# TensorE's expert loop begins behind the up-products; in the last stage the first sum moves to VectorE, 13 products of constants run on TensorE, and the sample tile takes 128 partitions

### What does this kernel compute?

```python
def _moe_ffn(h, w_router, b_router, w_e1, w_e3, w_e2, w_s1, w_s3, w_s2):
    ...
    def expert_block(args):
        tok, e = args
        return _swiglu(h_pad[tok], w_e1[e], w_e3[e], w_e2[e])

    y = lax.map(expert_block, (slot_tok.reshape(n_blocks, MOE_BLOCK), block_e))
    y = y.reshape(n_slots, d) * slot_gate[:, None].astype(h.dtype)
    routed = jax.ops.segment_sum(y, slot_tok, num_segments=n_tok + 1)[:n_tok]
    return routed + _swiglu(h, w_s1, w_s3, w_s2)
...
    ffn = _moe_ffn(...)
    x = _layer_norm(ALPHA * x + g2 * ffn, p['ln2_g'], p['ln2_b'])
```

### What does the change do?

In the expert phase the up-products of blocks 0 and 1 come ahead of TensorE's loop, and an iteration takes the hidden transposes of b, the row transposes of b + 2, the down-products of b and then the up-products of b + 2. The register loads that say which weights must have landed are made at the head of an iteration, those for block b + 2 too. In the final phase the residual rows of tile 0 are loaded with the gates and gains at the end of the expert phase; tile 0's sum is made by VectorE. TensorE begins with 13 products of constants, of 384 columns each, whose results nobody reads, and sums tiles 1 to 8. The sample tile lies as 128 partitions of 512 columns, each row on two partitions; two products with a matrix that pairs them make its sums over whole rows. Gates, gains and biases are loaded for both layouts.

```diff
@@ -3263,11 +3263,14 @@
                 return [pe.transpose(psum[:, k // 4, k % 4 * P:(k % 4 + 1) * P], hg[j][:, k:D:KD], cst["ident"][:])
                         for k in range(KD)]
 
-            def up(b, trio, par):
+            def landed(b):
                 even = load(pe, T_LAND + b, 16, 16 * FETCHES)
                 odd = load(pe, T_LAND + STEPS + b, 16, 16 * FETCHES)
-                pe.wait_ge(w_land[0], 2 * even)
-                pe.wait_ge(w_land[1], 2 * odd)
+                return even, odd
+
+            def up(b, trio, par, marks):
+                pe.wait_ge(w_land[0], 2 * marks[0])
+                pe.wait_ge(w_land[1], 2 * marks[1])
                 pe.wait_ge(hT_dve, b + 1)
                 pe.wait_ge(hT_act, b + 1)
                 for k in range(KD):
@@ -3278,29 +3281,30 @@
                         if k == KD - 1:
                             mm.then_inc(up_ps, 1)
 
+            first_marks = landed(0)
             pe.wait_ge(hg_land[0], 16)
             first = turn_rows(0)
             first[0].then_inc(hidT_ps, 1)
             first[1].then_inc(dn_ps, LANES)
             first[2].then_inc(up_ps, LANES)
             first[-1].then_inc(hT_ps, 2)
-            up(0, 0, 0)
+            up(0, 0, 0, first_marks)
+            second_marks = landed(1)
             pe.wait_ge(hg_land[1], 16)
             turn_rows(1)[-1].then_inc(hT_ps, 1)
+            up(1, 1 % TRIOS, 1, second_marks)
 
             def body(b, j, turn, n):
                 par = j % 2
-                even = load(pe, T_LAND + b, 16, 16 * FETCHES)
-                odd = load(pe, T_LAND + STEPS + b, 16, 16 * FETCHES)
-
-                with pe.If(b + 1 < n):
-                    up(b + 1, (j + 1) % TRIOS, 1 - par)
+                even, odd = landed(b)
+                after = j + 2
+                marks = landed(b + 2)
+
                 pe.wait_ge(hid_made, b + 1)
                 for k in range(2):
                     mm = pe.transpose(psum[:, 4, k * P:(k + 1) * P], hid[:, k:FE:2], cst["ident"][:])
                 mm.then_inc(hidT_ps, 1)
                 with pe.If(b + 2 < n):
-                    after = j + 2
                     pe.wait_ge(hg_land[after % RING], 16 * (UNROLL // RING) * turn + 16 * (after // RING + 1))
                     turn_rows(after % RING)[-1].then_inc(hT_ps, 1)
                 pe.wait_ge(hidT_made, b + 1)
@@ -3317,32 +3321,40 @@
                                            start=(k == 0), stop=(k == 1))
                             if c == k == 1:
                                 mm.then_inc(dn_ps, 1)
+                with pe.If(b + 2 < n):
+                    up(b + 2, after % TRIOS, par, marks)
 
             blocks(pe, body)
...
+F_LOADS = 3 * 3 + 1
 
 
 def load_final(sp, a, scr, w):
-    for s in range(2):
-        load_rows(sp, w["g2"][0:P if s == 0 else NS, s], scr["mod"], G2, s, w["land"])
-    sp.dma_start(w["lg"][:], a["ln2_g"][0].partition_broadcast(P)).then_inc(w["land"], 16)
-    sp.dma_start(w["lb"][:], a["ln2_b"][0].partition_broadcast(P)).then_inc(w["land"], 16)
+    sp.dma_start(w["x1_first"][:], scr["x1"][0:P]).then_inc(w["land"], 16)
+    for name, whole in (("g2", scr["mod"][0, G2:G2 + D]), ("lg", a["ln2_g"][0]), ("lb", a["ln2_b"][0])):
+        sp.dma_start(w[name][0][:], whole.partition_broadcast(P)).then_inc(w["land"], 16)
+        for c in range(2):
+            own = w[name][1][c * NS:(c + 1) * NS]
+            if name == "g2":
+                part = scr["mod"][1:, G2 + c * HALF:G2 + (c + 1) * HALF].unsqueeze(1).broadcast_to([NB, NT, HALF])
+            else:
+                part = whole[c * HALF:(c + 1) * HALF].partition_broadcast(NS)
+            sp.dma_start(own, part).then_inc(w["land"], 16)
...
+    NTL, WARM = TILES + 1, 13
...
+        def pieces(i, buf, dram, row):
+            if i < TILES:
+                return [(buf, dram[row:row + P])]
+            return [(buf[c * NS:(c + 1) * NS], dram[row:row + NS, c * HALF:(c + 1) * HALF]) for c in range(2)]
...
+                    for dst, src in pieces(i, f[l][:, i, 0:wide(i)], scr["acc"], l * ACC + i * P):
+                        sp.dma_start(dst, src).then_inc(f_land[i], 16)
+                if i >= 1:
+                    for dst, src in pieces(i, x1(i), scr["x1"], i * P):
+                        sp.dma_start(dst, src).then_inc(f_land[i], 16)
...
         def _(pe):
-            for i in range(NTL):
-                n = tile_rows(i)
-                pe.wait_ge(f_land[i], 16 * (LANES + 1))
-                if i >= 4:
+            def summed_rows(i):
+                pe.wait_ge(f_land[i], 16 * (LANES + 1) * (1 + i // TILES))
+                if i >= 5:
                     pe.wait_ge(scaled, i - 3)
-                for c in range(2):
+                for c in range(2 if i < TILES else 1):
                     for l in range(LANES):
-                        mm = pe.matmul(psum[0:n, 2 * (i % 4) + c, :], cst["ident"][0:n, 0:n],
-                                       f[l][0:n, i, c * 512:(c + 1) * 512], start=(l == 0), stop=(l == LANES - 1))
+                        mm = pe.matmul(psum[:, 2 * ((i - 1) % 4) + c, :], cst["ident"][:],
+                                       f[l][:, i, c * 512:(c + 1) * 512], start=(l == 0), stop=(l == LANES - 1))
                 mm.then_inc(summed, 1)
+
+            for c in range(WARM):
+                pe.matmul(psum[:, 7, 0:3 * P], cst["ident"][:], cst["warm"][:], start=True, stop=True)
+            for i in range(1, NTL):
+                summed_rows(i)
+            both = pair[:].rearrange("p a b -> p (a b)")
+            pe.wait_ge(pair_made, 1)
+            pe.wait_ge(x_made, NTL)
+            pe.matmul(psum[:, 0, 0:1], both, st[:, TILES, 0:1], start=True, stop=True).then_inc(mean_ps, 1)
+            pe.wait_ge(stats, 3 * TILES + 2)
+            pe.matmul(psum[:, 0, 1:2], both, st[:, TILES, 2:3], start=True, stop=True).then_inc(var_ps, 1)
...
+                total, square = st[:, i, 0:1], st[:, i, 2:3]
+                if i == TILES:
+                    act.wait_ge(mean_ps, 1)
+                    total, square = psum[:, 0, 0:1], psum[:, 0, 1:2]
+                nc.scalar.activation(st[:, i, 1:2], total, ACT.Copy, scale=-1.0 / D).then_inc(stats, 1)
                 act.wait_ge(stats, 3 * i + 1)
-                nc.scalar.activation(sq[0:n], x1[0:n, i], ACT.Square, bias=st[0:n, i, 1:2],
-                                     accum_out=st[0:n, i, 2:3]).then_inc(stats, 1)
+                nc.scalar.activation(sq[:, 0:wide(i)], x1(i), ACT.Square, bias=st[:, i, 1:2],
+                                     accum_out=st[:, i, 2:3]).then_inc(stats, 1)
                 act.wait_ge(stats, 3 * i + 2)
-                nc.scalar.activation(st[0:n, i, 3:4], st[0:n, i, 2:3], ACT.Sqrt, bias=eps[0:n], scale=1.0 / D
-                                     ).then_inc(root, 1)
+                if i == TILES:
+                    act.wait_ge(var_ps, 1)
+                nc.scalar.activation(st[:, i, 3:4], square, ACT.Sqrt, bias=eps[:], scale=1.0 / D).then_inc(root, 1)
...
             def front(i):
-                n, s = tile_rows(i), i // TILES
-                dve.wait_ge(summed, i + 1)
-                nc.vector.tensor_tensor(f[0][0:n, i], psum[0:n, 2 * (i % 4):2 * (i % 4) + 2, :].rearrange(
-                    "p a b -> p (a b)"), g2[0:n, s], ALU.mult).then_inc(scaled, 1)
+                s = i // TILES
+                at = f[0][:, i, 0:wide(i)]
+                if i == 0:
+                    dve.wait_ge(f_land[0], 16 * LANES)
+                    nc.vector.tensor_tensor(f[1][:, 0], f[0][:, 0], f[1][:, 0], ALU.add).then_inc(first_sum, 1)
+                    dve.wait_ge(first_sum, 1)
+                    both = f[1][:, 0]
+                else:
+                    dve.wait_ge(summed, i)
+                    bank = 2 * ((i - 1) % 4)
+                    both = psum[:, bank:bank + 2, :].rearrange("p a b -> p (a b)") if i < TILES else psum[:, bank, :]
+                nc.vector.tensor_tensor(at, both, g2[s][:], ALU.mult).then_inc(scaled, 1)
                 dve.wait_ge(scaled, i + 1)
-                nc.vector.scalar_tensor_tensor(x1[0:n, i], x1[0:n, i], ALPHA, f[0][0:n, i], ALU.mult,
-                                               ALU.add, accum_out=st[0:n, i, 0:1]).then_inc(x_made, 1)
+                nc.vector.scalar_tensor_tensor(x1(i), x1(i), ALPHA, at, ALU.mult, ALU.add,
+                                               accum_out=st[:, i, 0:1]).then_inc(x_made, 1)
 
             def times_gain(i):
-                n = tile_rows(i)
+                s = i // TILES
                 dve.wait_ge(xhat, i + 1)
-                nc.vector.tensor_tensor(x1[0:n, i], x1[0:n, i], lg[0:n], ALU.mult).then_inc(gain, 1)
+                nc.vector.tensor_tensor(x1(i), x1(i), lg[s][:], ALU.mult).then_inc(gain, 1)
                 dve.wait_ge(gain, i + 1)
-                nc.vector.tensor_tensor(x1[0:n, i], x1[0:n, i], lb[0:n], ALU.add).then_inc(done, 1)
```

(80 more changed lines are left out.)

### What did one profiled run look like?

One profiled execution on the slowest core, in us unless ns is written; L12 is line 12 of the kernel. 1 busy time (PEld: TensorE's weight loads), 2 busy tenths in 40 slices (PEclk: granted clock), 3 DMA queues, 4 the chain that ended last, 5 costly groups with the idle time before them and its releaser, 6 DMA issues. The chain is left out here.

```text
span 2300.5 us, 29570 instructions
## 1 busy us (share of the span) xinstructions
PE 1941.2 (84%) x9053; PEld 998.1 (43%) x9054; DVE 875.8 (38%) x1927; ACT 589.8 (26%) x1192; POOL 442.3 (19%) x799
## 2 busy tenths in 40 slices
PE   4799978963488778878998989999999999999955
PEld 1466666521166555444444543433434334333322
DVE  6210047589778553226556621111111111111107
ACT  2200013137577732232111111111111111111115
POOL 0220000134301110001440012222222222222210
PEclk8799988985598589988998989999999999999987
DMA  9700020001000045550251478879789888998767
GB/s 360 298 0 1 0 60 3 6 30 38 9 1 1 1 169 210 209 175 34 110 217 66 173 307 274 306 224 321 219 319 347 262 274 295 314 330 312 239 202 284
DMA packets 91985, 402.40 MB, mean 175 GB/s; under 512 B 25370, under 2 KB 32282, under 8 KB 62587
## 3 DMA queue, kind: packets, MB, share of 16 engines
q1 hardware_dynamic: 66882, 305.39, 35.1%
q0 software_dynamic: 23392, 91.27, 14.1%
q10 hardware_dynamic: 1632, 4.75, 0.5%
HBM read 355.93 MB, written 63.95 MB: 183 GB/s over the span
## 5 line engine op out<-in xcount | busy, mean ns | idle before, releaser
L3276 PE MATMUL psum<-wx,hT_x 128*64 128x512 f32 x2208 | 495.9, 601 | 41.4 <-DMA wx<-in_w_e 31.3
L3276 PEld LDWEIGHTS psum<-wx,hT_x 128*64 128x64 f32 x2208 | 184.4, 138 | 351.7 <-issue 351.7
L3202 DVE COPY hT_x<-psum 128x512 f32<-128x512 f32 x69 | 47.7, 691 | 552.5 <-PE psum L3263 552.5
L3316 PE MATMUL psum<-wx,hidT_x 128*64 128x512 f32 x1104 | 252.1, 598 | 1.3 <-ACT hidT_x L3219 1.3
L3219 ACT COPY hidT_x<-psum 128x256 f32<-128x256 f32 x69 | 25.7, 372 | 495.9 <-PE psum L3300 495.9
L3316 PEld LDWEIGHTS psum<-wx,hidT_x 128*64 128x64 f32 x1104 | 73.1, 136 | 128.0 <-issue 118.2
L3253 DVE TENSOR_SCALAR y_x<-psum,slot_gate 128x512 f32<-128x512 f32 x69 | 51.8, 751 | 194.8 <-PE psum L3316 180.8
L3191 POOL DMA_INDIRECT scr_acc<-y_x,add_idx x69 | 110.8, 1606 | 38.9 <-issue 38.9
L2494 PE MATMUL psum<-wx 128*128 128x512 f32 x256 | 112.8, 600 | 1.4 <-PEq L2115 1.4
L3226 ACT ACTIVATE y_x<-psum,slot_gate 128x512 f32<-128x512 f32 x69 | 47.4, 687 | 222.4 <-PE psum L3316 206.3
L1781 PE MATMUL psum<-vk,pT 128*128 128x64 f32 x576 | 84.1, 298 | 8.7 <-ACT pT L1657 8.6
(11 more groups left out here) (725 smaller groups left out, 3156.7 us busy)
## 6 DMA issues: line engine op xcount, KB each, us to landing
wx<-in_w_e SPq DMA_DIRECT2D x201, 1024.0 KB, 10.0
wa<-in_w_ada SPq DMA_DIRECT2D x8, 3072.0 KB, 13.2
xt<-in_x_prompt SPq DMA_DIRECT2D x16, 512.0 KB, 4.8
f<-scr_acc SPq DMA_DIRECT2D x16, 512.0 KB, 13.1
scr_acc<-zero SPq DMA_DIRECT2D x11, 512.0 KB, 13.7
wx<-in_w_out SPq DMA_DIRECT2D x2, 2048.0 KB, 12.1
scr_x<-x SPq DMA_DIRECT2D x8, 512.0 KB, 2.7
scr_h<-h SPq DMA_DIRECT2D x8, 512.0 KB, 3.6
```

Source lines behind the costliest of these rows:

```text
L3202: copy(hT[:, par, 4 * half:4 * half + 4], psum[:, half, :].rearrange("p (k c) -> p k c", k=4)).then_inc(done, 1)
L3276: mm = pe.matmul(psum[at, 2 + par, :].rearrange("p (j f) -> p j f", j=2), hT[:, par, k, at], w13[:, :, k], start=(k == 0), stop=(k == KD - 1))
L3316: mm = pe.matmul(psum[at, 5 + c, :], hidT[:, k, at], w2[:, k, c * 512:(c + 1) * 512], start=(k == 0), stop=(k == 1))
```

### How fast was the old version?

| | before |
|---|---|
| time, median of 3 runs | 2304.68 us (2303.04 to 2304.96) |
| profiled execution: its time, its span | 2302.25 us, 2300.5 us |
| busy share of the span: TensorE / VectorE / ScalarE / GpSimd | 84% / 38% / 26% / 19% |
| TensorE busy from 1400 to 1500 us and from 2100 to 2200 us | 97.48 us, 91.97 us of 100 |
| TensorE busy from 2237 to 2245, 2245 to 2258, 2258 to 2290 us | 0.09 of 8, 13.00 of 13, 20.70 of 32 us |
| VectorE busy in the same three stretches | 0.06, 5.80, 31.55 us |
| granted TensorE clock in the same three stretches | 0.50, 0.87, 0.88 |

### What did the forecast say?

The prediction took the expert loop to be bound by TensorE. From 2304.7 us it took 2 us for the loop and 4.9 us for the last stage, giving 2297.8 us, range 2291.5 to 2302.5.

### What happened to the run time?

Run time went down by 1.3%.

The changed kernel takes 2273.59 us (median of 4 runs, 2270.93 to 2281.77) against 2303.86 us before (2300.37 to 2304.96): ratio 0.9872, 95% interval 0.9855 to 0.9889. It is 30 us faster; 7 us were forecast, and the range reached down to 2291.5.

The account below looks back on a forecast made before the run.

Parts of the forecast that it names:

- The size of the gain in the loop: Expert loop: moving the loop's branch and four register loads behind the up-products saves 2 us, at most 8.7 us.
- At most 8.7 us can go; where weights are late nothing is won.: Expert loop: only TensorE's 31 waits for issue, 8.7 us, could go; the 37 waits for weights, 31.3 us, would stay.
- 0.28 us each.: Expert loop: length of each of TensorE's 31 waits for issue ahead of a block's first products, 8.7 us together.
- So the same sequencer work is split over two places, each partly covered by queued matmuls.: Expert loop: branch and loads move between up and hidden transposes, one condition stays before up; 2 us counted.
- The strongest way to the other side: Expert loop: loads behind up expose 0.28 us in each of 37 blocks, 10.4 us, giving 2310.2 us; slower had chance 0.07.
- The last stage: Final phase: 4.9 us less, from VectorE's full stretch beginning 2.5 us earlier and 2.4 us on the sample tile.
- Its first term: Last stage: tile 1 summed at 2251.2, tile 2 at 2254.7, so VectorE's full stretch begins 2.5 us earlier.
- The 13 products of constants: Start of last stage: they take 8.4 + 2 us, about 2237.4 to 2247.8, by when tile 1 should have landed.
- The second term: Sample tile in last stage: four operations of 1.14 to 1.23 us, two before its statistics and two after, halve; 2.4 us.
- the wait for its statistics: Sample tile in last stage: the wait from 2288.88 to 2292.28 stays, with a shorter square but two small products.

### Why was the prediction wrong?

**The main cause.** Between a block's down-products and the next up-products TensorE's sequencer, which works off the engine's list of instructions, had four register loads, two conditions and, at every sixth block, the loop's branch to work off. By the trace's records it began 0.02 us behind the start of the down-products and needed until 3.86 us, 4.27 where the loop turns; the down-products cover only 3.48 us, and up started 0.06 us behind the sequencer. So TensorE stood still for 0.43 us between most blocks and for 0.84 where the loop turns. Over the expert phase the distances from down to up add up to 281.4 us before and 253.3 after, 28.1 us less. The change moved most of that work behind the up-products. Shown by this: with two of the four loads moved behind up, and nothing else changed, the kernel took 2276.91 us instead of 2304.78; with two unused loads put back in their place it took 2299.6 us, and with four 2370.18.

**The size of the gain in the loop (forecast 2 us, at most 8.7; measured 26): wrong.** With the new loop alone, and the last stage as before, the kernel took 2278.83 us instead of 2304.78. The mechanism was named, sequencer work moved from one place to another, but its term was mis-sized in three steps.

- *"At most 8.7 us can go; where weights are late nothing is won."* This took the names in the table of waits at their word: 31.3 us for weights, 37 times, and 8.7 us for issue, 31 times. Taken one by one, the 67 idle times between down and up are nearly all alike: 60 lie between 0.23 and 0.73 us, under either name, and 7 between 1.94 and 3.71 us. Only those 7 were weights. After the change there are 7 such waits still (18.6 us), and the other 60 are gone. A mean of 0.85 us hid two groups.
- *"0.28 us each."* The idle time as printed is not what can be won. Records of neighbouring matmuls overlap by 0.17 us when nothing stands between them, so an idle time of 0.26 us is a loss of 0.43. The Trainium skill says in "Perfetto Trace Analysis", section "Tensor Engine Instruction (MATMUL, LD_WEIGHTS)", that the end of a TensorE record is estimated; the trace agrees, with 3.65 us of record in 3.48 us of time. Start-to-start distances are free of this.
- *"So the same sequencer work is split over two places, each partly covered by queued matmuls."* I took the cost to be split with the work. It is what exceeds the cover: below that, work is free. Two loads with the branch and two conditions ahead of up cost nothing; the third and fourth cost 0.34 to 0.43 us a block, the fifth and sixth their full 1.28 us. Behind up next to nothing came back: its distance to the hidden transposes went from 7.02 to 6.97 us at the median.

**The strongest way to the other side (loads behind up expose 0.28 us in 37 blocks, 2310 us): did not happen.** The same two misreadings had made it look possible. But the cover there is scanter than the length of the up-products, 7.0 us, says: by the sequencer's records 2.6 us pass from their start until it goes on to what follows them. Four loads behind them are done 6.6 us behind that start at the median, and too late in 14 of 69 blocks, by up to 0.56 us; with two loads they are done at 4.4 us. Single loads last longer there: 45 of the 279 in the expert phase of the changed kernel took over 0.6 us, and none before. This fits what two kernels with the old last stage took: 2278.83 us with all four loads behind up, 2274.51 with two of them put back ahead of up.

**The last stage (forecast 4.9 us less): right in kind, too large.** By the traces it lost 3.5 us; the new stage in the old kernel took 2300.59 us instead of 2304.78. Its first term was VectorE's full stretch, from tile 2 on, 2.5 us earlier; it came 1.5 us earlier. The 13 products of constants lasted to 11.3 us behind the start of the stage, not 10.4, and VectorE took up tile 1's sum at 14.8 us, not 13.8. But the products alone are not what failed. The prediction took it that the tiles would have landed in time, and had no term for tile 2: its last load landed at 2226.74, 14.5 us behind the start of the stage, just as TensorE came to it (2226.78), where the forecast had TensorE begin it at 13.8. By these times products that end at 10.4 us would have changed next to nothing for tile 2; that is an estimate, not a run. That last load is residual rows, which TensorE's sum does not use but waits for; both accumulators of the tile had landed at 2224.45. The products did raise TensorE's granted clock: 0.66 over the stage's first 8 us and 1.00 over the next 13, as against 0.50 and 0.89 before, the lower of its two levels (1.2 GHz) being 0.50. The second term, a sample tile of half the columns, was 2.4 us and gave 1.9 from tile 2 on; the wait for its statistics did stay, 3.6 us from the end of its sums to the reciprocal as against 3.4.

**What stays open.** Why single loads last longer behind the up-products is not known. The 7 remaining waits for weights were not tried, and the parts of the last stage were not run apart.

### What carries over to other kernels?

Before trusting a table of waits, list the waits one by one: a floor that all of them share, under whatever name, is a cost in every iteration, and its size is read from start to start against an unbroken stretch of the same products. In this kernel sequencer work (register loads, branches, conditions) ahead of a group of matmuls was free as long as the group before covered it, and cost its full length beyond that; so share it out between two groups, and look in the trace how late in each the sequencer gets on to what follows. Here a move of two lines (2276.91 us) was worth as much as the rebuilt loop (2278.83).

### What did the runs show that I had not expected?

- A register load is dear: with nothing left to cover them two more loads cost 1.28 us in each block, 0.64 us each. In the sequencer's records the load itself takes 0.30 us; the rest is the register operations and the check around it. The Trainium skill gives about 600 ns as the floor of a `tensor_load` in "DMA: Bandwidth & Descriptors", section "Latency and other measured facts". The trace does not agree: its TENSOR_LOAD records are 0.30 us at the median, and the measurement decides. The other place that shows the cost: the loop as changed has two loads ahead of the first row transposes, where nothing runs that could cover them, and the idle time there is 6.6 us instead of 5.3. Before:

```profile
PE psum L3263 <- PEq L2640: 5.3, 1, 5.3
```

- The loop's return adds 0.41 us (4.32 against 3.91 us from down to up) only where the cover is used up; with two loads less it adds nothing, though the branch stands where it stood.
- A kernel with 1.28 us more idle time in a block than another lost less than 67 times that: six loads ahead of up cost 71 us more than four (2370.18 against 2299.6), not 86, because the waits of 2 us and more for weights are absorbed (one distance above 5.7 us is left with six loads, 7 above 4.4 with four).
